# Reordering the first stage of a one-core transformer kernel: modulation rows, bias tables and square sums

### Which function is being tuned?

```python
def rmsnorm(x, g):
    xf = x.astype(jnp.float32)
    xf = xf * lax.rsqrt(jnp.mean(xf * xf, axis=-1, keepdims=True) + EPS)
    return (xf * g.astype(jnp.float32)).astype(x.dtype)

def modulate(h, shift, scale):
    return h * (1.0 + scale) + shift

lower = hgrn_lower_bounds(hgrn_lb_logits)          # softmax and cumulative sum
mod   = jnp.split((silu_c  @ ada_w[l] + ada_b[l])[:, None, :], N_MOD, axis=-1)
mod_c = jnp.split((silu_cc @ ada_w[l] + ada_b[l])[:, None, :], N_MOD, axis=-1)
t_ctx = mixer_inputs(modulate(rmsnorm(xc, norm_mix_g[l]), mod_c[0], mod_c[1]), w_in[l], ...)
t_lat = mixer_inputs(modulate(rmsnorm(x,  norm_mix_g[l]), mod[0],   mod[1]),   w_in[l], ...)
# later layers: bias = rel_bias[t5_bucket(distance)], one table per attention pattern
```

### Which lines change?

- ScalarE's queue issues the loads of `x` and `ctx`; SyncE's queue starts its weight stream behind the two constant loads.
- GpSimd loads the mixer's scan mask and triangular mask at the start, into a buffer that is free then; VectorE casts the scan mask and clears the score tiles in the first stage.
- Each of the four steps over the modulation rows now holds the row, the turn of the row before it, one table product and four of the squares. ScalarE copies the tables out of PSUM in place of VectorE.
- VectorE adds squares 0 to 6, so that two matmuls with `ones` make a sum in place of eight.
- GpSimd loads the next one-hot matrix right after it has issued a store.
- The lower bounds are computed at the start.
- TensorE's first projection waits for each normalised tile by itself, and no longer for all sixteen.

The diff, without the declarations of semaphores:

```diff
@@ -387,20 +388,26 @@
         def sp_first(sp):
             sp.e.dma_start(cols, I["cols"]).then_inc(s_cst, 16)
             sp.e.dma_start(cst, I["cst"][:, 0:CST["iota"][0] + 128]).then_inc(s_cst, 16)
-            sp.e.dma_start(xT, I["xT"]).then_inc(s_ldx, 16)
-            sp.e.dma_start(xc, I["ctxT"]).then_inc(s_ldxc, 16)
 
         def pool_first(pool):
             pool.e.dma_start(relx[0:32, :], I["rel"]).then_inc(s_rel, 16)
+            pool.e.dma_start(scanf, I["scanm"]).then_inc(s_msk, 16)
+            pool.e.dma_start(tri, I["tri"]).then_inc(s_msk, 16)
             for i, (name, nh, _, L) in enumerate(TABLES):
                 if i > 1:
-                    pool.wait_ge(s_tbm, last_chunk[i - 2])
+                    pool_table(pool, i - 2)
                 pool.e.dma_start(ohp[i % 2][0:33, 0:L], I["oh_" + name]).then_inc(s_oh[i % 2], 16)
-                pool.wait_ge(s_tbc, last_chunk[i])
-                a = TAB_AT[name]
-                pool.e.dma_start(scr[a:a + nh * L].rearrange("(h l) -> h l", h=nh),
-                                 tb[i % 2][0:nh, 0:L]).then_inc(s_tab, 16)
-                pool.wait_ge(s_tab, 16 * (i + 1))
+            pool_table(pool, 3)
+            pool_table(pool, 4)
+
+        def pool_table(pool, i):
+
+            name, nh, _, L = TABLES[i]
+            pool.wait_ge(s_tbm, last_chunk[i])
+            pool.wait_ge(s_tbc, last_chunk[i])
+            pool.wait_ge(s_tab, 16 * i)
+            a = TAB_AT[name]
+            pool.e.dma_start(scr[a:a + nh * L].rearrange("(h l) -> h l", h=nh), tb[i % 2][0:nh, 0:L]).then_inc(s_tab, 16)
 
         def pe_table(pe, i):
             for j, (t, a, b) in enumerate(chunks):
@@ -411,48 +418,86 @@
                     pe.e.matmul(banks[5 + j % 2][0:nh, 0:b - a], relx[0:33, c0:c0 + nh], ohp[i % 2][0:33, a:b], start=True,
                                 stop=True).then_inc(s_tbm, 1)
 
+        def act_table(act, i):
+            for j, (t, a, e_) in enumerate(chunks):
+                if t == i:
+                    nh = TABLES[i][1]
+                    act.wait_ge(s_tbm, j + 1)
+                    act.wait_ge(s_tab, 16 * (i - 1))
+                    act.e.activation(tb[i % 2][0:nh, a:e_], banks[5 + j % 2][0:nh, 0:e_ - a], ACTF.Copy).then_inc(s_tbc, 1)
+
+        def pe_first_sum(pe, j):
+            w, r = ((S, rx), (C, rc))[j]
+            pe.wait_ge(s_fadd, 6 * j + 6)
+            pe.e.matmul(banks[j][:, 0:w], ones, r, start=True, stop=False).then_inc(s_fsum, 1)
+            pe.wait_ge(s_fsq, 8 * j + 8)
+            pe.e.matmul(banks[j][:, 0:w], ones, tmp0[3][:, 0:w], start=False, stop=True).then_inc(s_fsum, 1)
+
         def pe_first(pe):
             pe.wait_ge(s_cst, 32)
-            for k in range(16):
-                w = S if k < 8 else C
-                pe.wait_ge(s_fsq, k + 1)
-                pe.e.matmul(banks[k // 8][:, 0:w], ones, tmp0[k % 4][:, 0:w], start=k % 8 == 0,
-                            stop=k % 8 == 7).then_inc(s_fsum, 1)
             pe.wait_ge(s_sil, 3)
             pe.wait_ge(s_set, 1)
-            pe.wait_ge(s_rel, 16)
             for b in range(4):
                 pe.wait_ge(s_row, b - 1)
                 pe_mod_row(pe, b, banks[2 + b % 2])
-                pe_table(pe, b)
-                pe.wait_ge(s_modt, b)
-                pe_mod_turn(pe, b, banks[4])
+                if b:
+                    pe.wait_ge(s_modt, b - 1)
+                    pe_mod_turn(pe, b - 1, banks[4])
+                    pe.wait_ge(s_rel, 16)
+                    pe_table(pe, b - 1)
+                if b % 2:
+                    pe_first_sum(pe, b // 2)
+            pe.wait_ge(s_modt, 3)
+            pe_mod_turn(pe, 3, banks[4])
+            pe_table(pe, 3)
             pe_table(pe, 4)
 
+        def act_first_square(act, j, k):
+            src, w = ((xT, S), (xc, C))[j]
+            act.wait_ge((s_ldx, s_ldxc)[j], 16)
+            if k > 3:
+                act.wait_ge(s_fadd, 6 * j + max(k - 4, 1))
+            act.wait_ge(s_fsum, 2 * j)
+            act.e.activation(tmp0[k % 4][:, 0:w], src[:, k, :], ACTF.Square).then_inc(s_fsq, 1)
+
+        def act_first_rms(act, j):
+            w, r = ((S, rx), (C, rc))[j]
+            act.wait_ge(s_fsum, 2 * j + 2)
+            act.e.activation(r, banks[j][:, 0:w], ACTF.Ln, scale=1.0 / D, bias=eps).then_inc(s_frms, 1)
+            act.wait_ge(s_frms, 2 * j + 1)
+            act.e.activation(r, r, ACTF.Exp, scale=-0.5).then_inc(s_frms, 1)
+
         def act_first(act):
+            act.e.dma_start(xT, I["xT"]).then_inc(s_ldx, 16)
+            act.e.dma_start(xc, I["ctxT"]).then_inc(s_ldxc, 16)
             act.wait_ge(s_cst, 32)
             act.e.activation(silc, col("c", 0, 16), ACTF.Silu).then_inc(s_sil, 1)
             act.wait_ge(s_sil, 1)
             act.e.activation(sil4[:, :, 0:2], sil3, ACTF.Copy).then_inc(s_sil, 1)
+            act.wait_ge(s_lb, 3)
+            act.e.activation(lbt[:, 32:64], lbt[:, 32:64], ACTF.Exp).then_inc(s_lb, 1)
             act_high(act, AHEAD)
             act.wait_ge(s_set, 1)
-            for j, (src, ld, w, r) in enumerate(((xT, s_ldx, S, rx), (xc, s_ldxc, C, rc))):
-                act.wait_ge(ld, 16)
-                for k in range(8):
-                    act.wait_ge(s_fsum, 8 * j + k - 3)
-                    act.e.activation(tmp0[k % 4][:, 0:w], src[:, k, :], ACTF.Square).then_inc(s_fsq, 1)
-                act.wait_ge(s_fsum, 8 * j + 8)
-                act.e.activation(r, banks[j][:, 0:w], ACTF.Ln, scale=1.0 / D, bias=eps).then_inc(s_frms, 1)
-                act.wait_ge(s_frms, 2 * j + 1)
-                act.e.activation(r, r, ACTF.Exp, scale=-0.5).then_inc(s_frms, 1)
             for b in range(4):
                 act_high(act, 4)
+                for k in range(4):
+                    act_first_square(act, b // 2, 4 * (b % 2) + k)
                 act_mod_row(act, b, banks[2 + b % 2])
-            act.wait_ge(s_lb, 3)
-            act.e.activation(lbt[:, 32:64], lbt[:, 32:64], ACTF.Exp).then_inc(s_lb, 1)
+                if b:
+                    act_table(act, b - 1)
+                if b % 2:
+                    act_first_rms(act, b // 2)
+            act_table(act, 3)
+            act_table(act, 4)
             act.wait_ge(s_m1, 2)
             act_normed(act, 0, hl, tmp0, S, [modt[:, k, 0:1] for k in range(KT)])
             act_normed(act, 1, hcl, tmp0, C, [modt[:, k, 1:2] for k in range(KT)])
+
+        def dve_first_add(dve, j, k):
+            w, r = ((S, rx), (C, rc))[j]
+            dve.wait_ge(s_fsq, 8 * j + k + 1)
+            dve.wait_ge(s_fadd, 6 * j + k - 1 if k > 1 else 0)
+            dve.e.tensor_tensor(r, tmp0[0][:, 0:w] if k == 1 else r, tmp0[k % 4][:, 0:w], ALU.add).then_inc(s_fadd, 1)
 
         def dve_first(dve):
             dve.e.memset(eps, EPS)
@@ -464,27 +509,17 @@
             for j, (nm, sc) in enumerate((("mq", 96 ** -0.5), ("dq", 0.125), ("sq", 0.125), ("nq", 0.125))):
                 t = dve.e.tensor_scalar(gsc[:, j:j + 1], col(nm), sc, None, ALU.mult)
             t.then_inc(s_set, 1)
-            dve.wait_ge(s_sil, 2)
-            dve.e.tensor_tensor(sil4[:, :, 2:4], sil3, sil4[:, :, 0:2].bitcast(F32), ALU.subtract).then_inc(s_sil, 1)
-            dve_low(dve, AHEAD)
-            for b in range(5):
-                if b < 4:
-                    dve_low(dve, 4)
-                for j, (t, a, e_) in enumerate(chunks):
-                    if t == b:
-                        nh = TABLES[b][1]
-                        dve.wait_ge(s_tbm, j + 1)
-                        dve.wait_ge(s_tab, 16 * (b - 1))
-                        dve.e.tensor_copy(tb[b % 2][0:nh, a:e_], banks[5 + j % 2][0:nh, 0:e_ - a]).then_inc(s_tbc, 1)
-                if b < 4:
-                    dve_mod_add(dve, b, banks[4])
-            dve_scaled(dve, 0, 8, "mix_g", 4)
             e0, e1 = lbt[:, 32:48], lbt[:, 48:64]
             l0, l1 = col("lbl", 0, 16), col("lbl", 16, 16)
             dve.e.tensor_tensor(lb, l0, l1, ALU.max).then_inc(s_lb, 1)
             dve.wait_ge(s_lb, 1)
             dve.e.tensor_tensor(e0, l0, lb, ALU.subtract).then_inc(s_lb, 1)
             dve.e.tensor_tensor(e1, l1, lb, ALU.subtract).then_inc(s_lb, 1)
+            dve.wait_ge(s_sil, 2)
+            dve.e.tensor_tensor(sil4[:, :, 2:4], sil3, sil4[:, :, 0:2].bitcast(F32), ALU.subtract).then_inc(s_sil, 1)
+            for v in scm + [sc2]:
+                t = dve.e.memset(v, 0.0)
+            t.then_inc(s_scz, 1)
             dve.wait_ge(s_lb, 4)
             dve.e.tensor_tensor(oml, e0, e1, ALU.add).then_inc(s_lb, 1)
             dve.wait_ge(s_lb, 5)
@@ -493,6 +528,18 @@
             dve.e.tensor_tensor(lb, e0, oml, ALU.mult).then_inc(s_lb, 1)
             dve.wait_ge(s_lb, 7)
             dve.e.tensor_scalar(oml, lb, -1.0, 1.0, ALU.mult, ALU.add).then_inc(s_lb, 1)
+            dve.wait_ge(s_msk, 32)
+            dve.e.tensor_copy(scanm.rearrange("p d t -> p (d t)"), scanf).then_inc(s_scz, 1)
+            dve_low(dve, AHEAD)
+            for b in range(4):
```

(32 more changed lines are left out.)

### Where does the old version spend its time?

The page is one execution under the profiler, slowest core; times in us unless marked ns, Lnnn a source line. Parts: engine busy times, 40 slices in busy tenths (PEclk is TensorE's granted clock), DMA queues, the critical chain, the costliest instruction groups (busy, mean ns, idle before and its releaser), DMA issues.

```text
span 5181.9 us, 57683 instructions
## 1 busy us (share of the span) xinstructions
PE 4800.7 (93%) x23136; PEld 3759.7 (73%) x23136; DVE 2650.1 (51%) x4869; ACT 2007.7 (39%) x2939; POOL 190.1 (4%) x354
## 2 busy tenths in 40 slices
PE   5998888999988999999999998887999999777999
PEld 3886666778877777788887884466888887534887
DVE  4556545347998666644445433424433433365442
ACT  4566444233346422232224325554323323644331
POOL 0000000000000011100000000000000000000000
PEclk8999999999999999999999999888999999756999
DMA  4112123323448755634442332021333333100332
GB/s 142 56 64 94 63 80 121 101 89 118 138 125 205 214 184 184 186 121 118 119 122 90 97 91 66 27 68 48 98 94 98 97 92 126 50 1 16 96 95 83
DMA packets 269658, 528.24 MB, mean 102 GB/s; under 512 B 149116, under 2 KB 149380, under 8 KB 268752
## 3 DMA queue, kind: packets, MB, share of 16 engines
q1 hardware_dynamic: 109872, 393.37, 24.6%
q0 software_dynamic: 28320, 97.63, 5.8%
q10 hardware_dynamic: 131200, 33.55, 3.0%
HBM read 465.96 MB, written 58.52 MB: 101 GB/s over the span
## 4 chain that ended last, share of the span: by engine, by line
PE 83%; DVE 8%; ACT 5%; issue 3%; DMA 1%; SPq 0%; POOL 0%; DVEq 0%; ACTq 0%; POOLq 0%
PE bank L202 25%; PE bank L204 25%; PE bank L203 25%; DVE arena L1926 1%; PE bank L1297 1%; PE bank L1836 1%; PE bank L1863 1%; ACT arena L1876 1%; DVE arena L1521 1%; PE bank L1848 1%; DVE r L192 1%; PE bank L728 1%; DMA gates_dram<-arena 0%; DVE arena L999 0%; PE bank L1752 0%
## 5 line engine op out<-in xcount | busy, mean ns | idle before, releaser
L202 PE MATMUL bank<-r,r 128*128 128x512 f32 (+2 forms) x5792 | 2275.4, 393 | 63.6 <-DVE r L279 25.5
L204 PE MATMUL bank<-r,r 128*128 128x512 f32 (+2 forms) x5792 | 2262.1, 391 | 0.0
L203 PE MATMUL bank<-r,r 128*128 128x512 f32 (+2 forms) x5792 | 2255.2, 389 | 0.0
L192 DVE TENSOR_TENSOR r<-arena,r 128x1024 fp32r<-128x1024 f32 (+2 forms) x751 | 902.8, 1207 | 1024.2 <-ACT r L182 1023.8
L202 PEld LDWEIGHTS bank<-r,r 128*128 128x128 f32 x5792 | 1099.8, 190 | 315.7 <-issue 52.5
L203 PEld LDWEIGHTS bank<-r,r 128*128 128x128 f32 x5792 | 1099.6, 190 | 240.0 <-issue 6.0
L182 ACT ACTIVATE r<-arena 128x1024 fp32r<-128x1024 f32 (+2 forms) x751 | 776.2, 1040 | 1268.1 <-PE bank L204 1219.8
L204 PEld LDWEIGHTS bank<-r,r 128*128 128x128 f32 x5792 | 1098.2, 190 | 232.1
L1537 DVE SCALAR_TENSOR_TENSOR arena<-bank,arena 128x512 f32<-128x512 f32 x256 | 188.5, 748 | 172.5 <-PE bank L204 172.2
L1848 PE MATMUL bank<-arena 128*128 128x128 f32 (+1 forms) x424 | 112.2, 379 | 121.8 <-DVE arena L1953 80.2
L1848 PEld LDWEIGHTS bank<-arena 128*128 128x128 f32 (+1 forms) x424 | 60.5, 178 | 188.5 <-DVE arena L1953 145.8
(11 more groups left out here) (312 smaller groups left out, 3479.8 us busy)
## 6 DMA issues: line engine op xcount, KB each, us to landing
arena<-in_pu_dram SPq DMA_DIRECT2D x128, 512.0 KB, 3.7
arena<-in_pv_dram SPq DMA_DIRECT2D x128, 512.0 KB, 3.7
arena<-in_wf_dram SPq DMA_DIRECT2D x64, 512.0 KB, 3.7
gates_dram<-arena ACTq DMA_DIRECT2D x8, 4096.0 KB, 24.2
arena<-gates_dram POOLq DMA_DIRECT2D x128, 256.0 KB, 3.0
arena<-in_ada_w_dram SPq DMA_DIRECT2D x48, 512.0 KB, 4.5
arena<-in_f1g_dram SPq DMA_DIRECT2D x44, 512.0 KB, 3.6
arena<-in_f1u_dram SPq DMA_DIRECT2D x44, 512.0 KB, 3.6
```

The source lines that it names most:

```text
L192: dve.e.tensor_tensor(lo[:, 0:w], raws[n % NRAW][:, 0:w], hi[:, 0:w].bitcast(F32), ALU.subtract).then_inc(s_lo, 1)
L202: pe.e.matmul(o, l[0], r[0], start=start, stop=False)
L203: pe.e.matmul(o, l[0], r[1], start=False, stop=False)
L204: return pe.e.matmul(o, l[1], r[0], start=False, stop=stop)
```

### What were the times without the change?

| | before |
|---|---|
| median of 3 runs | 5182.38 us (5178.26 to 5186.74) |
| the profiled execution, its own time | 5183.75 us |
| its span in the profile | 5181.9 us |
| TensorE matmul busy | 4800.7 us (93%) |
| VectorE busy | 2650.1 us (51%) |
| ScalarE busy | 2007.7 us (39%) |
| mean granted TensorE clock | 0.948 |
| chain that ended last, share of TensorE | 83% |
| 0 to 20 us: DMA share, rate | 0.86, 316 GB/s |
| 65 to 100 us: TensorE busy, granted clock | 10.17 of 35 us, 0.66 |

### What did the forecast say?

The first stage's end was to decide, with TensorE the bound from then on. Minus 26 us for the normalisation's start and minus 13 for the overlap, minus 39 rounded to minus 38 for colliding loads, gave 5144.5 us, range 5133 to 5158.

### Faster or slower?

The edit saved 0.65% of the run time.

The changed kernel takes 5148.43 us (median of 4 runs, 5145.76 to 5153.34) against 5183.25 us before (median of 4 runs, 5178.26 to 5186.74): 34.8 us less, ratio 0.9935 with a 95% interval of 0.9917 to 0.9952. The profiled execution took 5150.06 us, its span is 5148.3 us, and its spans before and after differ by 33.6 us.

A forecast was written before the change was run, and what follows sets the result against it.

The forecast's parts named there:

- the two orders in the first stage: First stage: square sums no longer precede modulation rows, tables no longer alternate store and reload; within the minus 26 us.
- The overlap: Mixer start, second term: first projection and most of the second run under the normalisation; minus 13 us.
- The 2.5 us that the prediction left: Behind the last normalised tile: time left because TensorE's 6 matmuls per tile are a little slower than VectorE's 0.8 us.
- Its tile each 0.8 us: Normalisation: VectorE was taken to deliver one tile in 0.8 us.
- ScalarE's waits in the first stage: First stage: a few microseconds held up for weights still landing, about 4 us for the last table's store and load.
- the term: First term, start of the normalisation: 60 us against 85.6, minus 26 us.
- The rival: Mixer start: TensorE at lower clock for about 200 more matmuls, costing 40 us, 5184 us; within 0.2% 0.03, slower 0.02.
- Taking the mask loads out of the mixer's start: Mixer start: mask loads and cast leave it, but TensorE was busy over them, so nothing was counted.
- The table loads of ScalarE: First stage, ScalarE's own work: four table loads at 1.28 us, 5.1 us of the 39 us.

### Why was the prediction right?

The change was forecast at 5144.5 us with a range of 5133 to 5158; the kernel takes 5148.43 us, 34.8 us less than before where 38 were forecast. Two separate gains make up nearly all of it, and each was shown by runs of its own.

**The main cause, 18 to 20 us: the two orders in the first stage.** Before, ScalarE did all squares and both sums before the first modulation row, and the five bias tables went to DRAM one after the other, each waiting for the store before it and for a new load. The sums put off the first table, and the chain of five tables then ran to 84 us whatever else was ready, 37.8 us from the first store (46.27 us) to the last (84.08 us). The chain of waits before, from there to the first normalised tile:

```profile
46.27 4.17 DMA tables_dram<-arena
...
58.62 1.85 DMA tables_dram<-arena
...
67.97 3.40 DMA tables_dram<-arena
...
78.03 1.97 DMA tables_dram<-arena
...
82.34 1.02 PE bank L411 x2
...
86.42 0.73 ACT r L288
```

With both orders put back into the changed kernel, the first normalised tile moved from 68.4 to 87.5 us (before: 86.4) and the kernel took 5168.7 us, 20.3 us more. What is then left of the change, the overlap aside, brings nothing: the kernel before with the overlap alone took 5167.0 us. With the sums alone in front again the tile came at 76.6 us and the kernel took 5161.7 us; with the tables alone in turn, at 73.9 us and 5157.9 us. So each order costs something by itself, 13.3 and 9.4 us by the medians: the sums in front keep the weights from landing, and of the tables in turn only the last one stands out as long as they start early (from its store at 63.7 us to the end of its copy at 72.7 us; the rows were through at 62 us). The traces, one of each kernel, show 8.2 and 5.5 us, which is less than the 19.1 us of both; the medians show no such difference, and whether the two orders make each other worse stays open. The prediction named both and took them together, so it did not hang on that.

**The overlap, 11 to 14 us.** The prediction gave 13 us to the first projection, and most of the second, running under the normalisation. The traces show 12.4 us between the start of the normalisation and the third projection. The 2.5 us that the prediction left between the last normalised tile and the third projection were 3.2 us (from 85.6 to 88.8 us; before, 15.6 us). Its tile each 0.8 us is that of `ctx`; a tile of `x` took 1.32 us. With the overlap alone taken away the changed kernel took 5159.8 us, 11.3 us more; with the overlap alone added the kernel before took 5167.0 us, 14.4 us less.

**The step that was mis-sized: ScalarE's waits in the first stage.** The prediction summed ScalarE's work to 39 us, let it begin near 15 us and allowed about 6 us of waits, 2 for weights and 4 for the last table; it came to a start of the normalisation at 60 us against 85.6, minus 26. ScalarE's work is 37.75 us in the trace. But it begins at 17.07 us, 2.1 us late, and its waits are 13.6 us (51.31 less 37.75), not 6: 4.1 us for weights still landing, 1.5 us for pairs of weight tiles that TensorE still held, 2.3 us for TensorE's square sum, and 5.3 us for table products, of which 2.9 us is the last one, whose one-hot matrix took 4.5 us to land. VectorE began at 63.5 us, yet after its first step on two tiles it stood 4.2 us for ScalarE, which had the last table copy in front; the rate of one tile per 1.32 us starts only at 68.4 us. So the term is minus 18, not minus 26: 2.1 us of late start and 7.6 us of waits more, 1.3 us of work less. What was missing is that three engines and the DMA hand work to each other in that stage, and each hand-over costs a little.

The late start goes with the masks. In all six traces in which GpSimd loads their 1 MB at the start, the first weight is converted between 17.1 and 17.8 us, and in the two without at 14.2 and 14.6 us; 1 MB at the 341 GB/s of the first 20 us is about 3 us, an estimate. The queue of `x` made no such difference (17.07 and 17.49 us). No run left out the mask loads alone, so what they cost the kernel is not shown.

**What the prediction had not counted, and where it had luck.** 3.2 us came from TensorE's clock: the trace of before has a stretch near 190 us at the lower clock of 1.2 GHz, behind a gap of TensorE, and the trace of after has none behind the same gap. Two of the other six traces have it too, with the changed code at that place, so it is chance of an execution and no gain of the change. In these two traces it made up a part of the missing 8 us: 18.0 and 12.4 and 3.2 are the 33.6 us by which the spans differ. Without it they would differ by 30.4 us, still inside the range.

**The rival.** The prediction's way to a time not faster was a long stretch at the lower clock under the fed-by-tile projection. The first matmuls were indeed 0.43 us apart, from 70.6 to 72.7 us, but before the change they were too, from 104.3 to 106.8 us, and from 75 us on the granted clock is full (1.00 between 75 and 85 us), although TensorE still pauses 0.36 us at each tile. It did not cost what the rival needed.

**Parts that did nothing.** The loads of `x` by ScalarE's queue: with them back on SyncE's queue the kernel took 5147.7 us, 0.7 us less, which is within the spread. Taking the mask loads out of the mixer's start: VectorE's wait of 6.4 us for them, seen in the kernel before with the overlap alone, was off the path, as the prediction had it.

The table loads of ScalarE, counted at 1.28 us each, were right, and nothing was added for emptying the engine. The Trainium skill's page "ScalarE: Activation LUTs", section "What ACT_TABLE_LOAD costs", states about 1283 ns for the load and about 1380 ns more for a drain at every switch to a different table set. This case's trace agrees with the first figure (1283 ns mean) and shows nothing of the second where the load stands alone on ScalarE: between 61.46 and 64.96 us two loads and two functions follow each other with no gap.

### What carries over to other kernels?

A chain of store, wait and load that runs beside the main work costs what of it stands out behind that work: look for what stands ahead of its first link as well as at the links. Here, started 13 us earlier, a chain of about 40 us stood out with its last turn alone, 9 us; with the square sums ahead of it too, it set the pace from its first store on. Where a consumer waits for all tiles of a producer, letting it follow tile by tile brought here 11 to 14 us, of the 15.5 us of work that had stood behind the wait, for one changed wait. When several engines feed each other in turns of 10 us, the busy time of the busiest one is a lower bound: here the stage took 51 us for 38 us of work.

### What did the runs show that was not expected?

- With `x` on ScalarE's queue the 0.4 MB of constants on SyncE's landed only at 12.99 us, while the DMA share of the first 20 us was 0.91; with `x` behind them on SyncE's queue they were there at 4.40 us, and before the change at 3.97. The first weight tile was nevertheless converted at 17.07 us with `x` on the other queue and at 17.49 us with it on the same.
- Putting 20.5 us of other work in front of the weight stream did not let the weights get ahead: with four raw buffers the DMA share fell to 0.21 in that stretch and rose to 0.69 behind it.
- The same first stage put the first normalised tile at 68.38 us in one execution and at 66.22 us in another, and that of before at 86.42 and at 83.64 us.
- A stretch at the lower clock early in the mixer appears in three of eight traces, behind the same gap of TensorE (8.42 of 10 us busy): before the change, with `x` loaded by SyncE (0.80 and 0.86 of full speed between 150 and 170 us), and with both orders undone (0.88 and 0.94 between 170 and 190 us). It does not appear in the changed kernel, whose program is the same there as in the latter two (1.00 from 120 to 200 us); what decides it stays open.
